# Gate and up products of three pairs of units per feed-forward as seven block products in place of eight

## The diff under test

Units 2 and 3, 5 and 6, 8 and 9 of each feed-forward are worked as pairs; units 0, 1, 4, 7 and 10 stay single. For a pair, the two halves of the tokens, the two halves of the 1024 inputs and the two units make a 2 x 2 by 2 x 2 product of blocks (each block product is 12 matmuls of 512 columns). In place of eight block products there are seven (the Strassen scheme in Winograd's form): four blocks of weights are summed or subtracted in float32 into t1 to t4 before they are split, four blocks of x are mixed once per feed-forward, and the outputs are put together from the banks by five sums on VectorE and two copies on ScalarE. Four combined blocks (t1 to t4) and the block b22 are split from buffers outside the three load slots; a fourth slot for split weights (w_hi and w_lo) is added, while the load slots stay three. The 11 units are written out in place of the loop. The bookkeeping of slots, loads and semaphore counts is generalised to these lists. The bytes loaded stay the same.

The core of the diff:

```diff
+UNIT_PLAN = (("one", 0), ("one", 1), ("two", 2), ("one", 4), ("two", 5), ("one", 7), ("two", 8), ("one", 10))
+ONES = [u for kind, u in UNIT_PLAN if kind == "one"]
+TWOS = [u for kind, u in UNIT_PLAN if kind == "two"]
+
+
+def ffn_items():
+
+    out, behind = [], []
+    for kind, u in UNIT_PLAN:
+        downs = [("dn", w) for w in behind]
+        if kind == "one":
+            out += [("g0", u), ("g1", u)] + downs
+            behind = [u]
+        else:
+            out += [("b11", u)] + downs + [(k, u) for k in ("b21", "t1", "t2", "b22", "t3", "t4")]
+            behind = [u, u + 1]
+    return out + [("dn", w) for w in behind]
+
+
+FFN_LIST = ffn_items()
+FFN_ITEMS = len(FFN_LIST)
+FFN_AT = {item: j for j, item in enumerate(FFN_LIST)}
+LOADED_ALONE = ("b22", "t1", "t2", "t3", "t4")
+
+
+def split_slots(items):
+
+    if items is FFN_LIST:
+        return [0, 1, 2, 0, 1] + [(3, 2, 0, 1)[(j - 5) % 4] for j in range(5, len(items))]
+    return [j % RING for j in range(len(items))]
...
+        mix_hi = [put(f"x_mixed{i}_hi", [4, P], F32R, at=shared + 16384 + 2048 * i) for i in range(4)]
+        mix_lo = [put(f"x_mixed{i}_lo", [4, P], F32R, at=shared + 24576 + 2048 * i) for i in range(4)]
+        p1, p5, u2, u3 = (put(name, [512], at=shared + 32768 + 2048 * i)
+                          for i, name in enumerate(("product1", "product5", "sum2", "sum3")))
+        b12, b22, t14, t2 = (put(name, [ITEM], at=shared + 40960 + 8192 * i)
+                             for i, name in enumerate(("block12", "block22", "sum_t1_t4", "sum_t2")))
+        w_hi.append(put("w_hi3", [ITEM], F32R, at=shared + 73728))
+        w_lo.append(put("w_lo3", [ITEM], F32R, at=shared + 81920))
...
+            def other_blocks(u):
+                former = u - 3
+                if former in TWOS:
+                    free12, free22 = FFN_AT["t3", former], FFN_AT["b22", former]
+                else:
+                    free12 = free22 = FFN_AT["g1", 1]
+                block(b12, 0, u + 1, p.base + (free12 + 1 + START), s_block12)
+                block(b22, 1, u + 1, p.base + (free22 + 1 + START), s_block22)
...
+            def block_product(kind, u, b, left_hi, left_lo, start):
+                slot = item(kind, u)
+                hi, lo = slot_view(w_hi[slot], 4, 512), slot_view(w_lo[slot], 4, 512)
+                for k in range(4):
+                    mm = product(pe, bank[b][:, :], left_hi(k), left_lo(k), hi[:, k, :], lo[:, k, :], start and k == 0,
+                                 k == 3, True)
+                mm.then_inc(s_used, 1)
...
+            def x_mixed(i):
+                pe.wait_ge(s_xsumlo, mixed_count(f, i))
+                return (lambda k: mix_hi[i][:, k, :]), (lambda k: mix_lo[i][:, k, :])
...
+            def one(u, behind):
+                both(u, 0)
+                if u == 1:
+                    turn_hidden(0)
+                    pe.wait_ge(s_xsum, 4 * f + 4)
+                if len(behind) == 2:
+                    turn_hidden(behind[0])
+                    turn_hidden(behind[1])
+                both(u, 1)
+                if len(behind) == 2:
+                    down_half(behind[0], 0)
+                    down_half(behind[0], 1)
+                if u == UNITS - 1 and rows_first:
+                    last_by_rows(behind[-1])
+                    return
+                down_half(behind[-1], 0)
+                turn_hidden(u)
+                down_half(behind[-1], 1)
+
+            def two(u, behind):
+                pe.wait_ge(s_hid[0], hide_done(f, behind, 0))
+                block_product("b11", u, 4, *x_block(0, 0), True)
+                down_half(behind, 0)
+                down_half(behind, 1)
+                pe.wait_ge(s_copied, count(COPIES, f, u, "p1"))
+                block_product("b21", u, 4, *x_block(0, 1), False)
+                pe.wait_ge(s_hid[1], hide_done(f, behind, 1))
+                block_product("t1", u, 5, *x_mixed(0), True)
+                pe.wait_ge(s_hid[0], hide_done(f, u, 0))
+                block_product("t2", u, 4, *x_mixed(1), True)
+                pe.wait_ge(s_copied, count(COPIES, f, u, "p5"))
+                block_product("b22", u, 5, *x_mixed(3), False)
+                pe.wait_ge(s_outs, count(OUTS, f, u, "u2"))
+                block_product("t3", u, 4, *x_mixed(2), False)
+                pe.wait_ge(s_outs, count(OUTS, f, u, "c12"))
+                block_product("t4", u, 5, *x_block(1, 1), True)
...
-            both(0, 0, 0, 0, True)
-            both(0, 1, 1, 1, True)
-            unit(1, 1, True)
-            unit(2, 0)
-            with pe.Fori(3, UNITS - 2 if rows_first else UNITS, 2) as u:
-                unit(u, 1)
-                unit(u + 1, 0)
-            if rows_first:
-                unit(UNITS - 2, 1)
-                last_by_rows(UNITS - 1)
-                return finish_by_rows
-            return finish
+            both(0, 0, True)
+            both(0, 1, True)
+            behind = [0]
+            for kind, u in UNIT_PLAN[1:]:
+                if kind == "one":
+                    one(u, behind)
+                    behind = [u]
+                else:
+                    two(u, behind[0])
+                    behind = [u, u + 1]
+            return finish_by_rows if rows_first else finish
...
+            def copy_product(kind, u, after, dst, b):
+                act.wait_ge(s_used, p.base + (FFN_AT[after, u] + 1 + START))
+                act.activation(dst[:, :], bank[b][:, :], ACT.Copy).then_inc(s_copied, 1)
...
+            def two(u):
+                copy_product("p1", u, "b11", p1, 4)
+                hi("t2", u)
+                act.wait_ge(s_used, p.base + (FFN_AT["b21", u] + 1 + START))
+                gate(u, 0, bank[4][:, 0:256], gate_act[:, 0, :])
+                hi("b22", u)
+                hi("t3", u)
+                copy_product("p5", u, "t1", p5, 5)
+                hi("t4", u)
+                hi("g0", u + 2)
+                act.wait_ge(s_outs, count(OUTS, f, u, "c12"))
+                gate(u + 1, 0, u2[:, 0:256], u2[:, 0:256])
+                hi("g1", u + 2)
+                act.wait_ge(s_outs, count(OUTS, f, u, "c22"))
+                gate(u + 1, 1, p5[:, 0:256], p5[:, 0:256])
+                hi("dn", u)
+                act.wait_ge(s_outs, count(OUTS, f, u, "c21"))
+                gate(u, 1, u3[:, 0:256], u3[:, 0:256])
+                hi("dn", u + 1)
...
+            def sum_t1(u):
+                j = FFN_AT["b11", u]
+                if u - 3 in TWOS:
+                    low_done("t4", u - 3)
+                dve.wait_ge(s_block12, blocks_loaded(u))
+                dve.wait_ge(loaded[p.raws[j]], p.loaded(j))
+                dve.tensor_tensor(t14[:, :], b12[:, :], raw[p.raws[j]][:, :], ALU.subtract).then_inc(s_sums, 1)
+
+            def sum_t2(u):
+                dve.wait_ge(s_block22, blocks_loaded(u))
+                dve.wait_ge(s_sums, count(SUMS, f, u, "t1"))
+                if u - 3 in TWOS:
+                    low_done("t2", u - 3)
+                dve.tensor_tensor(t2[:, :], b22[:, :], t14[:, :], ALU.subtract).then_inc(s_sums, 1)
+
+            def sum_t3(u):
+                dve.tensor_tensor(b12[:, :], b22[:, :], b12[:, :], ALU.subtract).then_inc(s_sums, 1)
+
+            def sum_t4(u):
+                j = FFN_AT["b21", u]
+                dve.wait_ge(s_sums, count(SUMS, f, u, "t2"))
+                low_done("t1", u)
+                dve.tensor_tensor(t14[:, :], t2[:, :], raw[p.raws[j]][:, :], ALU.subtract).then_inc(s_sums, 1)
...
+            def mix_x():
+                x21 = p1[:, :].rearrange("p (k t) -> p k t", k=4)
+                dve.wait_ge(s_xcopy, f + 1)
+                mix(0, b4[3], x21, ALU.add)
+                mix(2, b4[0], x21, ALU.subtract)
+                dve.wait_ge(s_xsum, mixed_count(f, 0))
+                mix(1, mixed[0][:, :, :], b4[0], ALU.subtract)
+                dve.drain()
+                mix(3, b4[1], mixed[1][:, :, :], ALU.subtract)
...
+            def one(u, behind, then):
+                if len(behind) == 2:
+                    lo_hidden(behind[0])
+                    lo("dn", behind[1])
+                    lo_hidden(behind[1])
+                if then is None:
+                    lo("dn", u)
+                else:
+                    sum_t1(u + 1)
+                    lo("b11", u + 1)
+                hide_from_bank(u, 0)
+                hide_from_bank(u, 1)
+                if then == "two":
+                    lo("dn", u)
+                    sum_t2(u + 1)
+                    lo_hidden(u)
+                    lo("b21", u + 1)
+                    sum_t3(u + 1)
+                    lo("t1", u + 1)
+                elif by_rows(f):
                     lo_hidden_rows(0)
                 else:
-                    lo_hidden(u, par)
-                if not last:
-                    lo(u * 3 + 4, 1)
-            lo(3, 0)
-            hide(0, 0)
-            hide(0, 1)
-            lo(4, 1)
-            lo_hidden(0, 0)
```

(196 more changed lines are left out.)

187 lines of the change are left out of this document (109 added, 78 removed).

## What the kernel has to compute

```python
D_MODEL = 1024; SEQ = 256; DEPTH = 2; D_FF = 2816

def rmsnorm(x, gain):
    y = x * rsqrt(mean(x * x, axis=-1) + 1e-6)
    return y * gain

def swiglu(h, w_in, w_out):                      # w_in 1024 x 5632, w_out 2816 x 1024
    gate, up = split(h @ w_in, 2, axis=-1)
    return (silu(gate) * up) @ w_out

for l in range(DEPTH):                           # once for each of the two blocks
    x = x + 0.5 * swiglu(rmsnorm(x, ffn1_norm[l]), ffn1_w_in[l], ffn1_w_out[l])
    x = x + mixer(rmsnorm(x, mix_norm[l]), ...)
    x = x + 0.5 * swiglu(rmsnorm(x, ffn2_norm[l]), ffn2_w_in[l], ffn2_w_out[l])
```

## Where the time went without the edit

| | |
|---|---|
| time, median of 3 runs | 2698.19 us (2697.89 to 2698.75) |
| the profiled execution's own time | 2697.87 us |
| its span in the profile | 2696.1 us |
| TensorE matmuls | 2679.8 us busy, 99% of the span, 16347 of them |
| VectorE | 1568.2 us, 58%, 1705 instructions |
| ScalarE | 1390.0 us, 52%, 1547 instructions |
| GpSimd | 116.5 us, 4% |
| granted clock of TensorE | 1.0 |
| chain of work that ended last | TensorE 92%, VectorE 5%, ScalarE 1%, issue 1% |
| transfers | 473.82 MB, mean 176 GB/s |

### Its profile

One profiled execution on the slowest core, in us unless ns is written; L12 is line 12 of the kernel. 1 busy time (PEld: TensorE's weight loads), 2 busy tenths in 40 slices (PEclk: granted clock), 3 DMA queues, 4 the chain that ended last, 5 costly groups with the idle time before them and its releaser, 6 DMA issues.

```text
span 2696.1 us, 40411 instructions
## 1 busy us (share of the span) xinstructions
PE 2679.8 (99%) x16347; PEld 2365.8 (88%) x16347; DVE 1568.2 (58%) x1705; ACT 1390.0 (52%) x1547; POOL 116.5 (4%) x146
## 2 busy tenths in 40 slices
PE   9999999999999999999999999999999999999999
PEld 7889999988888899998888889999888888999887
DVE  5457754664554586456545445666545545666644
ACT  5446674454544567645445445555445445655544
POOL 0000170000000004300000000000000000000000
PEclk9999999999999999999999999999999999999999
DMA  7556555465565555545556565445656555544653
GB/s 233 188 178 195 161 151 162 150 206 188 176 201 187 165 172 152 181 134 187 187 187 195 187 200 175 142 132 165 203 187 195 187 187 175 163 126 132 222 187 131
DMA packets 394891, 473.82 MB, mean 176 GB/s; under 512 B 28855, under 2 KB 360959, under 8 KB 394496
## 3 DMA queue, kind: packets, MB, share of 16 engines
q1 hardware_dynamic: 390334, 469.91, 55.1%
q10 hardware_dynamic: 4418, 1.90, 0.3%
HBM read 466.14 MB, written 5.64 MB: 175 GB/s over the span
## 4 chain that ended last, share of the span: by engine, by line
PE 92%; DVE 5%; ACT 1%; DVEq 1%; issue 1%; ACTq 0%
PE bank L353 28%; PE bank L355 28%; PE bank L354 28%; PE bank L829 1%; DVE w_lo L340 1%; DVE conv_acc L1788 1%; PE bank L495 1%; PE bank L1452 1%; PE bank L1428 1%; DVEq L1792 0%; DVEq L2592 0%; DVE part L2590 0%; DVE neg_max L2294 0%; PE bank L2237 0%; PE bank L2182 0%
## 5 line engine op out<-in xcount | busy, mean ns | idle before, releaser
L964 DVE TENSOR_TENSOR w_lo<-raw,w_hi 128x2048 fp32r<-128x2048 f32 x240 | 550.1, 2292 | 533.6 <-ACT w_hi L930 533.5
L353 PE MATMUL bank<-w_hi,xn_hi 128*128 128x512 f32 (+2 forms) x2144 | 783.9, 366 | 0.3
L355 PE MATMUL bank<-w_hi,xn_lo 128*128 128x512 f32 (+2 forms) x2144 | 776.4, 362 | 0.0
L354 PE MATMUL bank<-w_lo,xn_hi 128*128 128x512 f32 (+2 forms) x2144 | 776.0, 362 | 0.0
L930 ACT ACTIVATE w_hi<-raw 128x2048 fp32r<-128x2048 f32 x240 | 459.1, 1913 | 410.2 <-PE bank L355 410.2
L340 DVE TENSOR_TENSOR w_lo<-raw,w_hi 128x2048 fp32r<-128x2048 f32 (+2 forms) x190 | 412.3, 2171 | 201.1 <-ACT w_hi L334 200.7
L353 PEld LDWEIGHTS bank<-w_hi,xn_hi 128*128 128x128 f32 x2144 | 404.9, 189 | 62.5 <-issue 1.3
L355 PEld LDWEIGHTS bank<-w_hi,xn_lo 128*128 128x128 f32 x2144 | 404.8, 189 | 62.0
L354 PEld LDWEIGHTS bank<-w_lo,xn_hi 128*128 128x128 f32 x2144 | 405.2, 189 | 60.5 <-issue 0.5
L353 PE MATMUL bank<-xn_hi,w_hi 128*128 128x256 f32 (+1 forms) x1376 | 397.0, 289 | 1.3 <-DVE w_lo L340 1.3
L334 ACT ACTIVATE w_hi<-raw 128x2048 fp32r<-128x2048 f32 (+3 forms) x199 | 359.6, 1807 | 72.2 <-PE bank L355 69.9
(11 more groups left out here) (360 smaller groups left out, 2660.6 us busy)
## 6 DMA issues: line engine op xcount, KB each, us to landing
raw<-in_w_in SPq DMA_DIRECT2D x122, 1024.0 KB, 5.3
raw<-in_ffn_w_in SPq DMA_DIRECT2D x174, 512.0 KB, 4.7
raw<-in_ffn_w_out SPq DMA_DIRECT2D x44, 1024.0 KB, 5.0
raw<-in_ffn_w_gate SPq DMA_DIRECT2D x88, 512.0 KB, 4.0
raw<-in_ffn_w_up SPq DMA_DIRECT2D x88, 512.0 KB, 4.9
raw<-in_ffn_w_down SPq DMA_DIRECT2D x44, 1024.0 KB, 5.0
raw<-in_w_out SPq DMA_DIRECT2D x10, 1024.0 KB, 5.0
raw<-in_w_branch_b SPq DMA_DIRECT2D x8, 1024.0 KB, 9.5
```

Of the source, the lines that this page charges most:

```text
L353: pe.matmul(out, a_hi, b_hi, start=start, stop=False, skip_group_check=check)
L354: pe.matmul(out, a_hi, b_lo, start=False, stop=False, skip_group_check=check)
L355: return pe.matmul(out, a_lo, b_hi, start=False, stop=stop, skip_group_check=check)
L964: dve.tensor_tensor(w_lo[slot][:, :], raw[slot][:, :], w_hi[slot][:, :].bitcast(F32), ALU.subtract).then_inc(s_lo, 1)
```

## Measured

Change in run time: -0.31%.

The kernel after takes 2689.91 us (median of 8 runs; 2687.36 to 2692.98) beside 2698.32 us of the kernel before: a ratio of 0.9969, 95% interval 0.996 to 0.9978. That is 8.4 us faster, 0.3%, where 54 us were forecast.

A forecast was written before the change was run, and what follows sets the result against it. TensorE was taken to set the time: 65.7 us saved, less 12 us of waits (8 us in pairs, 4 us at feed-forward heads), keeps 54 us, giving 2644 us, range 2630 to 2672 us.

The forecast's parts named there:

- the 8 us of waits: Inside the pairs, between product, copy, sum and next product in the same bank: about 0.35 us per pair, 8 us.
- What is saved: TensorE's block products: 12 fewer matmuls per pair, 2.74 us; over 24 pairs 65.7 us, all on the path.
- VectorE has room in the pairs: VectorE's work over a single unit and a pair rises from 25.6 to 45.0 us, within 47.7 us of TensorE.
- The rival: In pairs, the chain between banks, VectorE and ScalarE lags TensorE: 3.5 us waits per pair, 2716 us; slower 0.05 chance.
- The head of a feed-forward: Waits for the four mixed blocks of x and first extra weight blocks: 0.5 us per feed-forward, 4 us.
- the transfers by their mean: Weight loads over the kernel: same bytes, at 189 GB/s before and some 200 after.

## Afterwards

### Why the prediction was wrong

The main cause: in each of the 8 feed-forwards TensorE stands still once, for 4.0 to 6.4 us, 40.1 us in all, because the weights of the first pair are loaded too late, and then runs for some 3 to 6 us at half its clock. With nothing changed but the point at which the loads of the two extra blocks are released (the split of the second item in place of the fourth), the kernel took 2646.87 us in place of 2689.91 us, and these waits came to 9.9 us. That time is within 3 us of the 2644 us forecast, but in part by luck: the 8 us of waits that the forecast had inside the pairs didn't come, and the heads still cost 11.7 us where it had 4 us.

- **What is saved: right.** Forecast were 12 matmuls of 0.228 us less per pair, 65.7 us over 24 pairs. 288 matmuls are gone, and the same sum in two following pairs starts 47.51 us apart (625.59 and 673.10 us), where three units took 50.4 us before and 47.7 us were forecast.
- **VectorE has room in the pairs: right, and the waits there were put too high.** Forecast were 45.0 us of its work in 47.7 us, and 0.35 us of waits per pair, 8 us. It is busy for 45.1 of 50 us in a stretch of pairs, 43 us in 47.7, and no wait inside a pair is found, so these 8 us didn't come. The rival, that the chain of product, copy, sum and next product in the same bank would cost 3.5 us per pair, didn't come about.
- **The head of a feed-forward: the step that failed.** The sum had 0.5 us for each, 4 us in all, for mixed blocks of x and the first extra blocks of weights to arrive, an estimate with no row behind it. Measured are 40.1 us of waits, and 1.8 us more for the mixed blocks in one place. The forecast took the transfers by their mean (189 GB/s before, some 200 after). At the head it isn't the mean that counts: b12 and b22 (the weights of a pair's second unit) and b11 (those of its first unit for the first 512 inputs) are asked for within 3 us, the stretch moves up to 378 GB/s with all transfer engines busy, and the second half of b11, last of the three in SyncE's order, lands 9.07 us after its issue began. With the loads released earlier the same load took 10.07 us: it came in time because it was asked for earlier, not because it ran faster. When these first loads may be issued, and when they are needed, is what the forecast left out. The Trainium skill (DMA: Bandwidth & Descriptors, Bandwidth) puts the fabric ceiling of the ports into SBUF at 435 GB/s; the rows of this stretch stay below it.
- **From transfer to TensorE: not foreseen.** VectorE works in a fixed order. The sum t1 (b12 - b11) stands ahead of the hidden values of unit 1, which need only banks long ready. So in the second feed-forward VectorE waited 3.4 us for data and TensorE 5.1 us for VectorE: the transfer's 3.4 us, and 1.7 us of t1 and the split of b11 (4.5 us together) that would have been in the way even with the data there. Over all eight, 30.3 us of the 40.1 us are the transfer's. With the hidden values put first and the loads left late, the kernel took 2669.68 us: 20.7 us of waits remained, in two other places, and some 5 us of its time are explained by neither waits nor clock.
- **The clock: left out of the sum.** It is 1.0 in all stretches of the kernel before, where TensorE's longest standstill is 1.3 us. Behind a wait of 5.06 us the granted clock was 0.50, and 12 matmuls started 0.43 us apart in place of 0.23. With the wait filled by 22 matmuls whose result nobody reads, the clock stayed at 1.0 and the kernel took 2677.59 us, 12.3 us less; the filling was longer than four of the waits, by 2.4 us in all, which makes about 15 us for the clock. The traces give 16 us: from the start of the turning to the start of the 60th matmul behind it the kernel after takes 14.5 to 16.0 us in the eight feed-forwards, and 13.2 us with the loads released earlier, 16.4 us in all.

The account closes to within a few us: 65.7 us saved, less 40.1 us of waits for hidden values, 1.8 us for a mixed block and about 15 us of half clock, leaves some 9 us; 8.4 us were measured. The waits are those of one execution of each kernel, and the spans of these two are only 5.2 us apart. With the loads released earlier it is 65.7 - 9.9 - 1.8 = 54.0 us, and 51.8 us were measured against the kernel before on the same chip.

Of the 9.9 us that remain, 1.2 us per feed-forward on average, the trace shows VectorE as the cause: in the second feed-forward it waits only 0.20 us for the transfer and then works through t1 and a split without a break, while TensorE waits 1.83 us. Taking t1 and b11 out of the way of the hidden values there didn't help: with the loads released earlier and the hidden values put first the kernel took 2659.45 us. The same VectorE time then lay ahead of the low part of the hidden values, and before it VectorE stood idle for the second gate of unit 1, 12.5 us over the eight feed-forwards; so 14.7 us of waits came up in front of the way down.

### What to carry to other kernels

A change that fits by its average load can still lose its gain at the start of each phase, where queues are empty and all first loads are asked for at once: cost the first use of every new load by when its buffer is released, what stands ahead of it in the issuing queue, and what the burst moves, and not by the mean rate. When an engine's fixed order puts work that waits for a transfer ahead of work that the bottleneck needs, look there first, but mend the late transfer: changing the order only moved the wait, and an instruction put first can stand waiting for its own input and hold up all behind it. And a standstill of TensorE can cost more than its length: here 40 us of waits cost about 15 us more by the half clock behind them.

### What the runs showed of the hardware that was not expected

Two waits of the same length were followed by different clocks. With the loads alone released earlier, after 1.83 us of standing still ahead of four transposes the matmuls stayed 0.23 us apart; after 1.84 us ahead of the way down, in the kernel with the loads released earlier and the hidden values put first, seven of them went 0.43 us apart. In that kernel eight such waits of 1.82 to 1.86 us stand ahead of the way down, and the clock fell behind two of them and not behind the other six. What decides it is open. Behind the waits of 4.0 to 6.4 us in the kernel after, the clock fell each time, but for a shorter time in three of the eight. So the cost of a standstill in clock could not be told from its length; it had to be read from the trace of each kernel.
